# Two MoE layers: the stretch between the output projection and the expert loop is put in another order

**Trace summary.** One profiled execution on the slowest core, in us unless ns is written; L12 is line 12 of the kernel. 1 busy time (PEld: TensorE's weight loads), 2 busy tenths in 40 slices (PEclk: granted clock), 3 DMA queues, 4 the chain that ended last, 5 costly groups with the idle time before them and its releaser, 6 DMA issues.

```text
span 1401.9 us, 17651 instructions
## 1 busy us (share of the span) xinstructions
PE 1323.0 (94%) x6596; PEld 679.3 (48%) x6596; DVE 381.4 (27%) x1173; ACT 351.5 (25%) x623; POOL 7.3 (1%) x31
## 2 busy tenths in 40 slices
PE   4998998999999999999977999999999999999985
PEld 1865455445445445444435746454444445445432
DVE  1395161222222222122114333221222222222123
ACT  2035132222222222222212222222222222222222
POOL 1000000000000000000000000000000000000000
PEclk8999999999999999999988999999999999999997
DMA  9997664999999999999997526799999999999991
GB/s 369 397 415 285 257 281 163 421 419 405 420 416 412 419 410 408 422 412 419 414 395 271 216 111 288 321 410 416 417 415 410 416 419 404 423 411 418 411 423 64
DMA packets 80664, 512.50 MB, mean 366 GB/s; under 512 B 8168, under 2 KB 9320, under 8 KB 23536
## 3 DMA queue, kind: packets, MB, share of 16 engines
q1 hardware_dynamic: 79744, 510.43, 89.0%
q10 hardware_dynamic: 880, 1.52, 0.3%
HBM read 510.87 MB, written 1.05 MB: 365 GB/s over the span
## 4 chain that ended last, share of the span: by engine, by line
PE 87%; DVE 6%; DMA 4%; ACT 2%; issue 0%; SPq 0%; DVEq 0%; ACTq 0%
PE PS L1222 32%; PE PS L1254 16%; PE PS L1205 10%; PE PS L1265 9%; PE PS L1192 4%; PE PS L1171 4%; DVE gates L1015 3%; DMA ring<-in_moe_w 3%; PE PS L1349 2%; PE PS L1239 2%; DMA ring<-in_ada_w 2%; PE PS L1135 2%; PE PS L1298 1%; PE PS L1379 1%; PE PS L1231 1%; ACT hT L533 1%
## 5 line engine op out<-in xcount | busy, mean ns | idle before, releaser
L1254 PE MATMUL PS<-ring,hidT 128*64 128x512 f32 x1024 | 233.8, 598 | 2.1 <-DVE hidT L925 2.1
L1222 PE MATMUL PS<-ring,xg 128*64 128x512 f32 x1024 | 226.8, 595 | 0.0
L1222 PE MATMUL PS<-ring,xn 128*64 128x512 f32 x1024 | 226.8, 595 | 0.0
L1205 PE MATMUL PS<-hot,xh 128*128 128x256 f32 x512 | 143.0, 312 | 6.3 <-DVE hot L883 4.7
L1222 PEld LDWEIGHTS PS<-ring,xn 128*64 128x64 f32 x1024 | 70.7, 137 | 130.4 <-issue 127.9
L1222 PEld LDWEIGHTS PS<-ring,xg 128*64 128x64 f32 x1024 | 70.7, 137 | 130.3 <-issue 127.9
L1205 PE MATMUL PS<-hot,xl 128*128 128x256 f32 x512 | 128.5, 283 | 0.0
L1254 PEld LDWEIGHTS PS<-ring,hidT 128*64 128x64 f32 x1024 | 67.8, 136 | 120.6 <-issue 109.6
L1205 PEld LDWEIGHTS PS<-hot,xh 128*128 128x128 f32 x512 | 98.3, 192 | 57.3 <-issue 49.2
L627 ACT ACTIVATE hid<-PS 128x256 f32<-128x256 f32 x66 | 25.4, 385 | 363.0 <-PE PS L1222 333.5
L923 DVE TENSOR_TENSOR hid<-PS,hid 128x256 f32<-128x256 f32 x66 | 28.0, 425 | 296.0 <-ACT hid L627 296.0
(11 more groups left out here) (207 smaller groups left out, 990.0 us busy)
## 6 DMA issues: line engine op xcount, KB each, us to landing
ring<-in_moe_w SPq DMA_DIRECT2D x408, 1024.0 KB, 10.7
ring<-in_ada_w SPq DMA_DIRECT2D x48, 1024.0 KB, 12.5
ring<-in_ev_w_in SPq DMA_DIRECT2D x10, 1024.0 KB, 15.7
ring<-in_sh_w SPq DMA_DIRECT2D x6, 1024.0 KB, 9.7
ring<-in_ev_w_out SPq DMA_DIRECT2D x4, 1024.0 KB, 11.9
ring<-in_od_w_in SPq DMA_DIRECT2D x4, 1024.0 KB, 15.4
ring<-in_od_w_out SPq DMA_DIRECT2D x4, 1024.0 KB, 13.3
x<-in_x SPq DMA_DIRECT2D x1, 1024.0 KB, 5.4
```

What stands on the lines that cost most here:

```text
L1205: ins = M(PS[:, 7, o:o + GW], half[:, c, k, :], hot[:, gp, c, :], start=(n == 0), stop=(n == 3))
L1222: ins = M(PS[rows, 6, :], xg[gp][:, k, tokens], w13[:, :, k, :], start=(k == 0), stop=(k == KD - 1))
L1254: ins = M(PS[rows, 4 + h, :], hidT[:, j, rows], slot_view(slots[2][0], 2)[:, j, h * 512:(h + 1) * 512], start=(j == 0), stop=(j == 1))
```

**Timings so far.**

| what | us |
|---|---|
| median of three runs | 1404.55 (1398.64 to 1404.93) |
| profiled execution, its own time | 1403.73 |
| span of its trace | 1401.9 |
| PE busy | 1323.0 (94%) |
| DVE busy | 381.4 (27%) |
| ACT busy | 351.5 (25%) |
| layer 0: end of the output projection to the first expert matmul (chain, 182.47 to 232.22) | 49.75 |
| layer 1: the same (826.11 to 875.57) | 49.46 |
| layer 0: both up matrices of the shared expert (chain, L1349 x64) | 13.88 |
| layer 0: eight ada units (L1135 x64) | 7.05 |
| layer 0: first quarter of the shared down matmuls (L1379 x4), and each later one | 3.41, 1.72 |

**Computes.**

```python
def reference(...):
    cond = jax.nn.silu(c)
    for l in range(DEPTH):
        mod = cond @ ada_w[l] + ada_b[l]
        sh1, sc1, g1, sh2, sc2, g2 = [m[:, None, :] for m in jnp.split(mod, 6, axis=-1)]
        ...                                   # mixer, output projection -> y
        x = x + g1 * y
        h = modulate(rmsnorm(x, norm2_g[l]), sh2, sc2)
        x = x + g2 * moe_ffn(h, ...)
    return rmsnorm(x, final_g)

def moe_ffn(h, ...):
    idx, wts = route(xf, w_router, bias)      # sigmoid scores, 4 of 8 groups, 8 of 64 experts
    routed = routed_experts(xf, idx, wts, w1, w3, w2)
    shared = (jax.nn.silu(xf @ s1) * (xf @ s3)) @ s2
    return shared + routed
```

**Modification.** The order of the work is changed on all engines. TensorE makes the gate rows first; the ada units are split around the transposes and the logits (layer 0), or four of them are put ahead of the output projection (layer 1). The modulation is shared by ScalarE (pieces 0 to 3) and VectorE (4 to 7). The positions come between the two up matrices of the shared expert, and the list of further blocks between the halves of the second. The two up matrices change banks, so that silu reads bank 5. ScalarE loads the Sqrt table with a dummy operation ahead of the squares, and the Sigmoid table ahead of the modulation. Copying the gate moves between the two squares, and the gate row of layer 1 is taken behind the selection.

```diff
+            def load_table(func):
+                nc.scalar.activation(unused[:], eps[:, 0:1], func)
-            def square_sums(n):
+            def square_sums(n, between=lambda: None):
+                load_table(ACT.Sqrt)
                 if n == 0:
                     act.wait_ge(x_landed, 16)
                 for c in range(TC):
...
+                    if c == 0:
+                        between()
...                                                   # ScalarE
             def moe(l):
-                square_sums(2 * l + 1)
-                modulate(2 * l + 1)
-                copy_gate(l, 1)
+                square_sums(2 * l + 1, lambda: copy_gate(l, 1))
+                load_table(ACT.Sigmoid)
+                modulate(2 * l + 1, range(4))
...
-                nc.scalar.activation(shs, PS[:, 4, :], ACT.Silu).then_inc(shared_silu, 1)
+                nc.scalar.activation(shs, PS[:, 5, :], ACT.Silu).then_inc(shared_silu, 1)
...                                                   # VectorE, in route(l), behind sel
+                if l == 0:
+                    take_row(1, 1)
...                                                   # VectorE
             def moe(l):
                 f = main[l]
                 scale_x(2 * l + 1, range(1))
-                take_row(1, 1 + l)
+                if l == 1:
+                    take_row(1, 2)
                 scale_x(2 * l + 1, range(1, TC))
                 if l == 1:
                     params(1, 1)
+                modulate(2 * l + 1, range(4, KD))
                 route(l)
+                place_tokens(l)
+                count_blocks(l)
                 for n in range(2):
                     slot_weight_columns(n, n)
                     one_hot(n, n).then_inc(f.hot_ready, 1)
-                dve.wait_ge(shared_silu, l + 1)
-                V.tensor_tensor(shid.rearrange("p m t -> p (m t)"), PS[:, 5, :], shs, ALU.mult
-                                ).then_inc(shared_hidden, 1)
+                rank_blocks(l)
                 for n in range(2, 4):
                     one_hot(n, n).then_inc(f.hot_ready, 1)
                 block_list(l)
+                dve.wait_ge(shared_silu, l + 1)
+                V.tensor_tensor(shid.rearrange("p m t -> p (m t)"), PS[:, 4, :], shs, ALU.mult
+                                ).then_inc(shared_hidden, 1)
...                                                   # TensorE
             def moe(l):
                 n = 2 * l + 1
+                pe.wait_ge(gate_ready, 2 * l + 1)
+                gate_rows(l, 1)
                 if l == 0:
                     pe.wait_ge(params_ready, 3)
-                    ada_units(1, 1)
-                    transposes(n)
+                    ada_units(1, 1, range(3))
+                    transposes(n, range(1))
+                    ada_units(1, 1, range(3, 4))
+                    transposes(n, range(1, TC))
+                    ada_units(1, 1, range(4, 6))
                 else:
-                    ada_units(1, 2)
+                    ada_units(1, 2, range(4, KD))
                     transposes(n, range(1))
                     param_columns(1, 1)
                     transposes(n, range(1, TC))
-                pe.wait_ge(gate_ready, 2 * l + 1)
-                gate_rows(l, 1)
                 pe.wait_ge(hT_ready, KD * (n + 1))
...                                                   # half logits
                 ins.then_inc(halves_filled, 1)
+                if l == 0:
+                    ada_units(1, 1, range(6, KD))
                 pe.wait_ge(halves_taken, l + 1)
...                                                   # logits
-                pe.wait_ge(row_taken, 5 + l)
-                for j in range(2):
-                    if j:
-                        pe.wait_ge(gate_ready, 2 * l + 2)
...                                                   # both up matrices of the shared expert
-                ins.then_inc(shared_filled, 1)
+                pe.wait_ge(gate_ready, 2 * l + 2)
+                shared_up(0, 0)
+                shared_up(0, 1).then_inc(shared_used, 1)
                 pe.wait_ge(sel_ready, l + 1)
                 pe.wait_ge(scores_ready, l + 1)
...                                                   # positions and counts
                 ins.then_inc(pos_filled, 1)
+                pe.wait_ge(row_taken, 5 + l)
+                shared_up(1, 0)
+                pe.wait_ge(count_ready, l + 1)
+                ...                                   # running sum of the blocks -> cum_filled
+                shared_up(1, 1).then_inc(shared_filled, 1)
+                pe.wait_ge(over_ready, l + 1)
+                ...                                   # list -> list_filled
...                                                   # gathers and shared down matmuls
-                pe.wait_ge(count_ready, l + 1)
-                ...                                   # running sum and list, here before
...                                                   # TensorE, layer 1 ahead of the MoE
             gate_rows(1, 0)
+            ada_units(1, 2, range(4))
             output(1, lambda kk: None)
             moe(1)
```

More of the change, by code:

```diff
@@ L91, in trunk @@
         stat = sb("stat", [P, 4])
+        unused = sb("unused", [P, 1])
         scl = sb("scl", [P, 2, KD])
@@ L842, in route, with place_tokens @@
                 own.step(V.tensor_tensor(wsp[:, :, 1, 0:E], wts[:], wsp[:, :, 0, 0:E].bitcast(F32), ALU.subtract))
+            def place_tokens(l):
                 dve.wait_ge(pos_filled, l + 1)
@@ L850, in route, with count_blocks @@
                 own.wait()
-            def block_list(l):
-                tokens, blocks, last = (need[0:E, NMORE + i:NMORE + i + 1] for i in range(3))
+            tokens, blocks, last = (need[0:E, NMORE + i:NMORE + i + 1] for i in range(3))
+            def count_blocks(l):
                 own.step(V.tensor_copy(tokens, PS[0:E, 6, HB + P:HB + P + 1]))
@@ L859, in block_list, with rank_blocks @@
                 V.tensor_reduce(blocks, need[0:E, 0:NMORE], AX_X, ALU.add).then_inc(count_ready, 1)
+            def rank_blocks(l):
                 dve.wait_ge(cum_filled, l + 1)
-                own.step(V.tensor_copy(last, PS[0:E, 4, 0:1]))
+                own.step(V.tensor_copy(last, PS[0:E, 2, 0:1]))
                 own.wait()
                 V.tensor_scalar(over[0:E, :], slotno[0:E, :], last, None, ALU.is_ge).then_inc(over_ready, 1)
+            def block_list(l):
                 dve.wait_ge(list_filled, l + 1)
-                own.step(V.tensor_copy(ctl[0:1, TAB_E:TAB_E + LIST], PS[0:1, 4, 8:8 + LIST]))
-                own.step(V.tensor_scalar(ctl[0:1, TAB_A:TAB_A + LIST], PS[0:1, 4, 8:8 + LIST], E - 1.0, None, ALU.min))
-                own.step(V.scalar_tensor_tensor(out=over[0:1, :], in0=PS[0:1, 4, 8 + LIST:8 + 2 * LIST], scalar=-1.0,
+                own.step(V.tensor_copy(ctl[0:1, TAB_E:TAB_E + LIST], PS[0:1, 3, 8:8 + LIST]))
+                own.step(V.tensor_scalar(ctl[0:1, TAB_A:TAB_A + LIST], PS[0:1, 3, 8:8 + LIST], E - 1.0, None, ALU.min))
+                own.step(V.scalar_tensor_tensor(out=over[0:1, :], in0=PS[0:1, 3, 8 + LIST:8 + 2 * LIST], scalar=-1.0,
                                                 in1=slotno[0:1, :], op0=ALU.mult, op1=ALU.add))
-                own.step(V.tensor_scalar(ctlf[0:1, 1:1 + LIST // QUAD], PS[0:1, 4, 8:8 + LIST:QUAD], E - 0.5, None,
+                own.step(V.tensor_scalar(ctlf[0:1, 1:1 + LIST // QUAD], PS[0:1, 3, 8:8 + LIST:QUAD], E - 0.5, None,
                                          ALU.is_lt))
@@ L1339, in moe, with shared_up @@
                 ins.then_inc(logits_filled, 1)
-                pe.wait_ge(row_taken, 5 + l)
-                for j in range(2):
-                    if j:
-                        pe.wait_ge(gate_ready, 2 * l + 2)
+                def shared_up(j, m):
                     s = landed_wait(("shared", l, j))
                     wv = slot_view(s, KD)
[L1347 to L1352, removed]
-                ins.then_inc(shared_filled, 1)
+                    for k in range(KD):
+                        ins = M(PS[:, 5 - j, m * HB:(m + 1) * HB], wv[:, k, m::2], hT[:, k, :],
+                                start=(k == 0), stop=(k == KD - 1))
+                    return ins
+                pe.wait_ge(gate_ready, 2 * l + 2)
+                shared_up(0, 0)
+                shared_up(0, 1).then_inc(shared_used, 1)
                 pe.wait_ge(sel_ready, l + 1)
@@ L1365, in moe @@
                 ins.then_inc(pos_filled, 1)
+                pe.wait_ge(row_taken, 5 + l)
+                shared_up(1, 0)
+                pe.wait_ge(count_ready, l + 1)
+                blocks = need[0:E, NMORE + 1:NMORE + 2]
+                M(PS[0:E, 2, 0:1], before[0:E, 0:E], blocks, start=True, stop=False)
+                M(PS[0:E, 2, 0:1], ident[0:E, 0:E], blocks, start=False, stop=True).then_inc(cum_filled, 1)
+                shared_up(1, 1).then_inc(shared_filled, 1)
+                pe.wait_ge(over_ready, l + 1)
```

(7 more changed lines are left out.)

**After the run.** Run time went down by 0.53%.

Seven runs of the changed kernel gave a median of 1394.71 us (1393.47 to 1397.68), seven of the kernel before on the same chip 1404.28 us. The ratio is 0.9947, with a 95% interval of 0.9928 to 0.9967: faster by about half a per cent. The two traces differ by 9.7 us of span. The kernel before spreads by more than that: of 19 runs beside the variants 5 took 1395.9 to 1399.35 us at a mean granted clock of 0.978 to 0.981 and 14 took 1402.75 to 1407.54 us at 0.971 to 0.977, with its trace (1403.73 us, 0.974) like the latter, so part of the 9.7 us can be the clock of that one execution.

A forecast was written before the change was run, and what follows sets the result against it. TensorE was taken to set the pace, so time saved ahead of the loop moves the whole loop. Gains of 6 us (layer 0), 2.5 (layer 1) and 2.5 (Sqrt loads) sum to 11 us: 1393.5 us, range 1387 to 1400.

The forecast's parts named there:

- the mechanism of layer 0: Layer 0 ahead of its loop: TensorE's waits for modulated input and one-hots go, filled by ada units and shared matmuls; 6 us.
- its sum of 11 us: Whole kernel: gains of 6 us in layer 0, 2.5 in layer 1 and 2.5 from the Sqrt table load.
- The forecast's 6 us for layer 0: Layer 0: gain from lost waits and from first gather and shared-down matmuls no longer slow behind the one-hots wait.
- The terms that it names: Layer 0: waits hT 2.2, hot 2.4, xn 0.6, lsum 0.5, over 0.5 us; slow gather and shared-down matmuls some 1 us.
- the first wait: Layer 0: TensorE's 2.2 us wait for hT, the modulated input, said to go mostly.
- Two engines for the modulation: ScalarE and VectorE make four pieces each: layer 0's 2.2 us wait goes mostly; layer 1's row shrinks from 3.77 to 2.4.
- Layer 1, forecast at 2.5 us of gain: Layer 1: shorter modulation, hot and list waits gone, less gate rows and a new wait for sel; 2.5 us, perhaps more.
- a gain of 1.4 and 3 us against 1.1 and 1.5 lost: Layer 1: modulation row 3.77 to about 2.4, hot and list waits 3 us; against gate rows 1.1, sel wait 1.5.
- The tables, forecast at 2.5 us: Sqrt table load, 1.28 us, leaves the chain ahead of layer 1 and of the last norm: 2.5 us.
- The way to the other side: Ada units 6 and 7 free slots some 7 us later, expert loads late, DMA-paced loop: 1409 us; chance of slower 0.04.

**Why the prediction was right in total, and where its steps were wrong.**

The forecast was 1393.5 us with a range of 1387 to 1400, and the kernel took 1394.71, of 1404.28 before. It had the mechanism of layer 0 right, but that its sum of 11 us is close to the 9.7 us between the traces is in part luck, because its errors cancel. Layer 1 gave 2.6 us less than forecast and the early table loads 1.7 less; layer 0's stretch ahead of its loop gave 1.4 more, and its loop 1.6 us that stood in no term. The 9.7 us themselves are between two single executions, and the kernel before took from 1395.9 to 1407.54 us in its runs.

**The main cause.** Ada units, the slices of the conditioning weights that TensorE multiplies in any case, now stand in layer 0 where it used to wait. With those units put back in one block, layer 0's stretch between output projection and loop took 48.67 us instead of 42.38, of 49.75 before: 6.3 of the 7.4 us that this stretch gained. Of the 6.3, 3.6 are waits and 2.7 busy time, from matmuls that no longer run at the lower clock. The positions of the tokens, moved between the two up matrices of the shared expert, carry less: with them put back the stretch took 44.18 us.

The forecast's 6 us for layer 0 named rightly the waits that went. It did not name the two that came, 1.4 us for the selected experts and 0.6 for the shared expert's hidden values. It allowed 1 us for the first gather and the first quarter of the shared down matmuls, slow behind the wait for the one-hots; these fell from 5.49 to 3.1 us. The half-logits, the router's first 16 matmuls, it had not counted; they fell from 3.26 to 1.95. The terms that it names come to 7.2 us, and it took 6 without saying how much of the first wait would stay.

**Two engines for the modulation.** The forecast credited part of layer 0's gain to ScalarE and VectorE sharing the modulation, and let layer 1's 3.77 us of modulation shrink to 2.4; they shrank to 1.9. With ScalarE doing all of it, layer 0 took 42.13 us and layer 1 75.59 in one run, against 42.38 and 77.22 with two engines. This step was wrong: TensorE got its modulated input 1.4 us sooner, but VectorE's share delays its own splitting of x, and so the choice of experts. With ScalarE alone no wait for the selected experts is listed.

**Layer 1, forecast at 2.5 us of gain, gained nothing** (77.12 us before, 77.22 after, from the end of the mixer's gate rows to the first expert matmul). Its terms, a gain of 1.4 and 3 us against 1.1 and 1.5 lost, come to 1.8 us and not 2.5. The mechanism was in the text, a new wait for the selected experts since only one shared matrix covers VectorE's choice of them, but its size was not: 1.5 us was allowed, 2.7 measured, and nothing for the clock, which fell to 0.58 behind it. Moving 2.1 us of VectorE's work from ahead of that choice to behind it took the wait away: the layer fell to 72.57 us, and the kernel to 0.9891 of the kernel before. With the positions put back behind both shared matrices layer 1 took 75.76 us, so without that move their new place was a loss for this layer.

The Trainium skill, page "TensorE: Matmul & The Clock Gate", section "What's actually happening", says that the throttled clock is the default and that activity lifts it. The traces agree as to direction: 0.50 to 0.62 behind waits, 1.00 in the busy stretches.

**The tables, forecast at 2.5 us, were worth 0.8.** The term took the whole load of 1.28 us off the chain at two places, ahead of layer 1 and of the last norm. Without the early loads the two places grew by 0.5 and 0.3 us only. VectorE makes the second half of the residual ahead of the first scaling: in the changed kernel the square root is done at 743.19 us, but VectorE is busy with the residual until 744.08. The Sigmoid table bought nothing that shows: without both early loads the two layers' stretches were 42.38 and 77.26 us. The Trainium skill, page "ScalarE: Activation LUTs", section "What ACT_TABLE_LOAD costs", gives 1283 ns for a load and 1380 ns more for a drain. The load agrees (1.28 us). In the kernel before it starts 0.02 us behind the square's last instruction, and the square root follows 0.01 us behind the load, so no run here shows the drain.

**What the sum did not have.** Layer 0's loop was 1.6 us shorter, 1.2 of it at one wait for expert weights ahead of the overflow blocks, which take the tokens that did not fit (7.0 us before, 5.8 after). That wait was 5.1 to 8.0 us in five variants whose work there is the same, so this part can't be put down to the change.

**The way to the other side**, expert loads landing late and a loop paced by DMA, at 1409 us, did not come: the changed kernel's waits list no DMA wait in the main loop, only that same one ahead of the overflow blocks.

**What to carry to other kernels.**

Independent matmuls are worth most in the places where TensorE waits: here they took away 3.6 us of waiting and 2.7 us of slower matmuls. When work is moved to a second engine to shorten one wait, follow that engine to its next product: here VectorE had 2.82 us of idle time ahead of the choice of experts, the change used it up, and TensorE waited for the selection instead, 1.4 us in layer 0 and 2.7 us in layer 1. A load on the chain is worth only its distance to the next thing that ends there: 0.5 and 0.3 us here for a load of 1.28.

**What the runs showed of the hardware.**

One and the same wait is not always followed by the lower clock. In the kernel before TensorE waits 2.36 us for the one-hots in both layers; in layer 0 the next 5.5 us run at 0.50, in layer 1 the next 12 us at 1.00. The wait for hT (the modulated input) of 1.8 us in layer 1 left the clock at 1.00 in the changed kernel, and in the variant with one VectorE operation moved behind the choice of experts it was 0.62 behind it, with the half-logits at 3.37 instead of 1.95 us. The whole kernel follows the clock in the same way: the kernel before took 1395.9 us in a run with a mean granted clock of 0.981, and 1407.54 us in one with 0.971. A difference of 1 to 3 us between two variants of such a stretch can be the clock alone, and has to be read with the granted clock beside it.
